# Attention queries laid out by residue, scores as half-height products, and a residual added by transposes

## The edit

A core's own 128 queries are put in the order of their residue modulo 4, 32 queries each. A query of one residue sees, of the far 768 keys, only the 192 of the same residue, so a head's softmax and turns work on the 256 near keys and 256 columns for the far ones: 192 of them the group's keys, the other 64 masked. Two groups have the mask in front and two behind, so that the turned blocks fall in place; GpSimd clears the far part of the turned probabilities, and three ScalarE copies put the blocks back in the order of tokens. The bias of every head comes from memory in full (448 columns a head, eight heads) once the values are done, in place of a first bias and a step. Keys and queries keep high and low parts in tensors of their own; a pair's scores are three products per half and head on 64 rows, the two heads on different row halves and score tensors. The halo's scores are eight products as before. The projection tiles of the stage have two banks, the turns one bank. The order of the stage is new: both heads' scores of a pair come together. q and b tiles leave out two columns, and the residual is added by transposes.

```diff
 def mixer_steps(NJ):
...
+    conv = [("p", what, j) for j in range(NJ) for what in "cub"]
+    for j in range(NJ):
+        a, b = 2 * j, 2 * j + 1
+        steps.append(("qk", j))
+        if j == 0:
+            steps.append(("qkh",))
+        if j == 1:
+            steps.append(("tph",))
+        steps += [conv.pop(0), ("exp", a)]
+        if j >= 1:
+            steps.append(("pv", j - 1))
+        steps += [("exp", b), ("soft", a)]
+        if j == 0:
+            steps.append(("softh",))
+        steps += [conv.pop(0), ("soft", b)]
+        if j >= 1:
+            steps += [("as", j - 1), ("cst", j - 1)]
+        steps.append(("tp", a))
+        if j == 0:
+            steps.append(conv.pop(0))
+        steps += [conv.pop(0) if j < NJ - 1 else ("outA", 0), ("tp", b)]
+    return steps + [("cst", NJ - 1), ("outA", 1), ("pv", NJ - 1), ("outA", 2), ("as", NJ - 1)] + [("outA", d) for d in range(3, OUT_EARLY)]
...
 def ring_banks(uses):
...
+        banks = (2, 3, 4, 5) if use[0] == "K" or use[:2] == ("p", "q") else (4, 5) if use[0] in ("p", "cst") else range(6)
...
         def _(sp):
...
+            sp.wait_ge(v_full, NT)
             sp.dma_start(bias[:], bias_d).then_inc(bias_in, 16)
-            sp.dma_start(half_log[:], half_log_d).then_inc(log_in, 16)
...
         def _(pool):
...
+            pool.wait_ge(ring_full, number["K", NJ - 1, 1] + 1)
+            for h in range(HEADS):
+                pool.memset(probT[:, h, 0:FAR_TILES, HALO:OWN], 0.0).then_inc(probT_zeroed, 1)
...
         def _(act):
...
-                    for h in (2 * j, 2 * j + 1):
-                        staged = k_stage[own(h), n % 2, :]
-                        act.activation(half(k_parts[own(h), h, :], hf), staged, ACT.Copy).then_inc(k_hi_made, 1)
+                    act.activation(half(k_hi[:, j, :], hf), k_stage[:, n % 2, :], ACT.Copy).then_inc(k_hi_made, 1)
...
+                    act.wait_ge(probT_zeroed, h + 1)
+                    act.activation(probT[:, h, FAR_TILES:NT, HALO:OWN].rearrange("p c (i g) -> p c g i", g=GROUPS),
+                                   turn[:, 0:NEAR].rearrange("p (c g i) -> p c g i", c=NEAR // P, g=GROUPS), ACT.Copy)
+                    for chunk in range(2):
+                        ins = act.activation(far_turned(h, chunk),
+                                             turn[:, NEAR + chunk * P:NEAR + (chunk + 1) * P].rearrange("p (a b i) -> p a b i", a=2, b=2),
+                                             ACT.Copy)
+                    ins.then_inc(turn_drained, 1)
...
         def _(dve):
...
+                    dve.tensor_tensor(half(k_lo[:, j, :], hf), k_stage[:, n % 2, :], half(k_hi[:, j, :], hf).bitcast(F32),
+                                      ALU.subtract).then_inc(k_split, 1)
...
+                        dve.tensor_tensor_reduce(logit[:, slot, 0:NEAR], scores[h % 2][:, S - NEAR:S], bias[:, h, 0:NEAR],
+                                                 1.0, -3e38, ALU.add, ALU.max, m_near[:, h:h + 1])
+                        for g in range(GROUPS):
+                            rows = group_rows(g)
+                            ins = dve.tensor_tensor_reduce(logit[rows, slot, far_place(g)], scores[h % 2][rows, g * FAR:(g + 1) * FAR],
+                                                           bias[rows, h, NEAR:SEEN], 1.0, -3e38, ALU.add, ALU.max, m_far[rows, h:h + 1])
...
         def _(pe):
...
-                        for hf in range(2):
-                            pe.matmul(half(score, hf), q_hi[:, unit, HALO:OWN], half(k_parts[:, unit, :], hf), start=True, stop=False)
-                            ins = pe.matmul(half(score, hf), q_lo[:, unit, HALO:OWN], half(k_parts[:, unit, :], hf),
-                                            start=False, stop=True)
+                    for hf in range(2):
+                        for n, (queries, keys) in enumerate(((q_hi, k_hi), (q_hi, k_lo), (q_lo, k_hi))):
+                            for h in (2 * j, 2 * j + 1):
+                                ins = pe.matmul(half(scores[h % 2], hf), queries[own(h), j, HALO:OWN], half(keys[own(h), j, :], hf),
+                                                start=n == 0, stop=n == 2)
...
+                elif s[0] == "qkh":
+                    v_bank_free(pe, 7)
+                    pe.wait_ge(q_split, NJ)
+                    pe.wait_ge(k_split, 2 * NJ)
...
+                    tokens = slice(0 if s[1] in "cu" else HALO, WIDE)
...
-                        pe.matmul(down_banks[d // 4][:, at:at + P], xm[:, d, HALO:OWN], ident[:, :], start=False, stop=False)
+                        pe.matmul(down_banks[d // 4][:, at:at + P], xm[:, d, HALO:OWN], ident[:, :], start=False, stop=False, is_transpose=True)
```

More of the change, by code:

```diff
@@ L40 @@
 X_RING, WV_RING, WK_RING, PROB_RING, A_RING, WD_RING = 3, 3, 2, 3, 4, 4
-OUT_EARLY = 5
+GROUPS = 4
+NEAR = 2 * P
+OUT_EARLY = 6
 PLAIN = 2
@@ L46 @@
 SPLIT_LAG = 1
-HALO_AT = 2
 FIRST = 256
 WARM_UP = 12
[L52 to L60, removed]
 def key_order(S):
-    far = S - 2 * P
-    return [4 * m + g for g in range(4) for m in range(far // 4)] + list(range(far, S))
+    far = S - NEAR
+    return [GROUPS * m + g for g in range(GROUPS) for m in range(far // GROUPS)] + list(range(far, S))
 def mixer_steps(NJ):
@@ L80, in mixer_steps @@
             steps.append(("p", "q", j))
[L81 to L100, removed]
@@ L110, in out_steps, with out_order @@
+    return steps + [("cst", NJ - 1), ("outA", 1), ("pv", NJ - 1), ("outA", 2), ("as", NJ - 1)] + [("outA", d) for d in range(3, OUT_EARLY)]
+def out_order(d, NJ, KT):
+    first = list(range(NJ, KT - 1)) + list(range(NJ - 2))
+    rest = [NJ - 2, KT - 1]
+    return (first, rest + [NJ - 1]) if d == 0 else (first + rest, [NJ - 1])
 def out_steps(KT):
@@ L136, in ring_banks, with build_program @@
 def ring_banks(uses):
-    first_out = next(n for n, use in enumerate(uses) if use[0] == "out")
-    last = {2: -3, 3: -2, 4: -1}
+    last = {}
     plan = {}
     for n, use in enumerate(uses):
[L143 to L148, removed]
+        banks = (2, 3, 4, 5) if use[0] == "K" or use[:2] == ("p", "q") else (4, 5) if use[0] in ("p", "cst") else range(6)
+        if use[0] == "out" and use[1] < 4:
+            plan[use] = (use[1], "scores")
+        else:
+            bank = min(banks, key=lambda b: last.get(b, -1))
+            plan[use] = (bank, last.get(bank))
+        last[plan[use][0]] = n
     return plan
-def build_program(nc, head_d, xt, xo, wv, wk, wa, wb, wd, params_d, gf, bias_d, half_log_d, halo_bias_d, out):
+def build_program(nc, head_d, xt, xo, wv, wk, wa, wb, wd, params_d, gf, bias_d, halo_bias_d, out):
     KT, _, S = xt.shape
@@ L172, in build_program @@
     a_order = {(what, j): n for n, (what, j) in enumerate((w, j) for w in "qcub" for j in range(NJ))}
-    tps = [s for s in mix_steps if s[0] == "tp"]
+    tps = [s for s in mix_steps if s[0] in ("tp", "tph")]
     tp_number = {s: n for n, s in enumerate(tps)}
-    units = score_units(NJ)
-    place = {unit: n for n, unit in enumerate(units)}
-    UNITS, HEADS = len(units), 2 * NJ
+    HEADS = 2 * NJ
+    FAR = (S - NEAR) // GROUPS
+    SEEN = NEAR + FAR
+    WIDTH = NEAR + 2 * P
+    FAR_TILES = (S - NEAR) // P
     HALO_ROWS, HALO_LOW = HEADS * HALO, 32
@@ L282, in b_slot @@
             return b_early[:, B_EARLY - 1 - slot] if slot < B_EARLY else b_late[:, slot - B_EARLY]
[L284 to L287, removed]
+        scores = [ctx.enter_context(nc.psum_tensor(f"score{n}", [P, S], F32)) for n in range(2)]
+        rest = [ctx.enter_context(nc.psum_tensor(f"bank{n}", [P, 512], F32)) for n in range(4, 8)]
+        banks = [t[:, n * HALF:(n + 1) * HALF] for t in scores for n in range(2)] + [t[:, :] for t in rest]
+        score = scores[0]
+        turn = banks[6]
         pv_bank = banks[7]
@@ L334, in own, with group_rows, far_place, by_group @@
             return slice(HD, P) if h % 2 else slice(0, HD)
-        def opposite(h):
-            return own(h + 1)
+        def group_rows(g):
+            return slice(g * P // GROUPS, (g + 1) * P // GROUPS)
+        def far_place(g):
+            start = NEAR + g % 2 * (2 * P - FAR)
+            return slice(start, start + FAR)
+        def by_group(t):
+            return t.rearrange("p (i g) -> p g i", g=GROUPS)
+        def far_turned(h, chunk):
+            flat = probT[:, h].rearrange("p t q -> p (t q)")
+            start, pair, odd = chunk * OWN + HALO, 3 * OWN + 2, OWN + 1
+            pairs = flat[:, start:start + 2 * pair].rearrange("p (a r) -> p a r", r=pair)
+            groups = pairs[:, :, 0:2 * odd].rearrange("p a (b s) -> p a b s", s=odd)
+            return groups[:, :, :, 0:P].rearrange("p a b (i f) -> p a b i f", f=GROUPS)[:, :, :, :, 0]
         def v_bank_free(eng, bank):
@@ L553, in _ @@
                 elif s[0] == "tp":
-                    _, unit, hf = s
-                    t = turn[tp_number[s] % 2]
+                    h = s[1]
                     act.wait_ge(turn_full, tp_number[s] + 1)
```

(167 more changed lines are left out.)

140 lines of the change are left out of this document (66 added, 74 removed).

## What the kernel has to compute

```python
h = rmsnorm(x, norm1_g)
q, k, v, b, c, u = split(h @ w_in, 6)                  # 512 columns each
# attention, 8 heads of 64, three dilated causal windows with a slope per head, one softmax:
# token t sees t-128..t; every 4th of t-512..t; every 16th of t-2048..t
attn = group_rmsnorm(dilated_attention(q / 8, k, v), attn_out_g, 8)
y = group_rmsnorm(b * causal_dwconv(c * u, mix_conv_w), conv_out_g, 8)     # width 3
x = x + concat([attn, y]) @ w_out
g, val = split(causal_dwconv(rmsnorm(x, norm2_g) @ ffn_up, ffn_conv_w), 2) # 2816 each, width 3
x = x + (silu(g) * val) @ ffn_down
out = rmsnorm(x, final_norm_g)
```

## The kernel as it stood

| what | value |
|---|---|
| time, median of 3 | 285.62 us (285.59 to 285.82) |
| the profiled execution's own time | 286.07 us |
| its span, slowest core (all cores) | 284.3 us (282.6 to 284.3) |
| busy: PE / PEld / DVE / ACT / POOL | 276.4 / 249.5 / 187.9 / 119.2 / 1.7 us |
| granted TensorE clock, mean of a core | 0.995 to 1.0 |
| HBM read | 57.81 MB |
| the chain that ended last | PE 95%, DMA 2%, ACT 1% |

### One profiled run, no edit

The page is one execution under the profiler, slowest core; times in us unless marked ns, Lnnn a source line. Parts: engine busy times, 40 slices in busy tenths (PEclk is TensorE's granted clock), DMA queues, the critical chain, the costliest instruction groups (busy, mean ns, idle before and its releaser), DMA issues.

```text
span 284.3 us, 4915 instructions; the slowest of 8 cores (282.6 to 284.3 us)
## 1 busy us (share of the span) xinstructions
PE 276.4 (97%) x1910; PEld 249.5 (88%) x1910; DVE 187.9 (66%) x431; ACT 119.2 (42%) x226; POOL 1.7 (1%) x12
## 2 busy tenths in 40 slices
PE   8899999999999999999999999999999999999992
PEld 7688888878888889899989999999999999999981
DVE  2795471477556649697871239997777787777772
ACT  2973451433334332555574354334232332323252
POOL 2000000000000000000000000000000000000000
PEclk9999999999999999999999999999999999999999
DMA  7999974005561928999259599979999999624001
GB/s 195 246 291 254 308 238 115 0 1 121 178 160 61 206 91 222 297 314 339 89 139 236 179 272 304 316 238 327 345 320 344 330 291 330 256 76 143 6 0 74
DMA packets 17046, 58.64 MB, mean 206 GB/s; under 512 B 1904, under 2 KB 2288, under 8 KB 17024
## 3 DMA queue, kind: packets, MB, share of 16 engines
q1 hardware_dynamic: 16736, 57.88, 67.7%
q10 hardware_dynamic: 288, 0.46, 0.4%
HBM read 57.81 MB, written 0.52 MB: 205 GB/s over the span
## 4 chain that ended last, share of the span: by engine, by line
PE 95%; DMA 2%; ACT 1%; issue 0%; DVE 0%; SPq 0%; ACTq 0%
PE bank L942 30%; PE score L942 13%; PE bank L880 9%; PE bank L882 9%; PE bank L881 9%; PE bank L905 4%; PE bank L909 3%; PE bank L906 3%; PE bank L1025 3%; PE bank L1041 3%; DMA x_raw<-in_xt 2%; PE score L1008 1%; PE score L1009 1%; PE score L905 1%; PE score L909 1%; PE score L906 1%
## 5 line engine op out<-in xcount | busy, mean ns | idle before, releaser
L942 PEld LDWEIGHTS bank<-h_own,a_ring 128*128 128x128 f32 x256 | 30.8, 190 | 1.2
L942 PE MATMUL bank<-h_own,a_ring 128*128 128x132 f32 x256 | 30.9, 276 | 0.0
L942 PEld LDWEIGHTS bank<-h_norm,b_early 128*128 128x128 f32 x256 | 30.1, 190 | 0.6
L942 PE MATMUL bank<-h_norm,b_early 128*128 128x130 f32 x256 | 30.6, 274 | 0.0
L519 ACT ACTIVATE act_z<-z_g 128x128 f32<-128x128 f32 x22 | 6.8, 309 | 49.4 <-DVE z_g L694 49.4
L647 DVE TENSOR_TENSOR wd_lo<-wd_raw,wd_hi 128x1024 fp32r<-128x1024 f32 x21 | 25.6, 1218 | 0.0
L880 PE MATMUL bank<-h_hi,wk_hi 128*128 128x512 f32 x64 | 25.3, 395 | 0.0
L881 PE MATMUL bank<-h_lo,wk_hi 128*128 128x512 f32 x64 | 24.9, 390 | 0.0
L882 PE MATMUL bank<-h_hi,wk_lo 128*128 128x512 f32 x64 | 24.9, 389 | 0.0
L486 ACT ACTIVATE wd_hi<-wd_raw 128x1024 fp32r<-128x1024 f32 x22 | 23.0, 1044 | 0.0
L942 PE MATMUL score<-h_norm,b_early 128*128 128x130 f32 x192 | 22.9, 274 | 0.0
(11 more groups left out here) (182 smaller groups left out, 513.1 us busy)
## 6 DMA issues: line engine op xcount, KB each, us to landing
b_early<-in_wb SPq DMA_DIRECT2D x40, 512.0 KB, 11.6
wd_raw<-in_wd SPq DMA_DIRECT2D x22, 512.0 KB, 12.0
a_ring<-in_wa SPq DMA_DIRECT2D x16, 512.0 KB, 9.8
b_late<-in_wb SPq DMA_DIRECT2D x12, 512.0 KB, 13.3
x_raw<-in_xt SPq DMA_DIRECT2D x7, 512.0 KB, 6.1
wk_raw<-in_wk SPq DMA_DIRECT2D x4, 512.0 KB, 7.3
wv_raw<-in_wv SPq DMA_DIRECT2D x7, 256.0 KB, 5.9
x_own<-in_xo SPq DMA_DIRECT2D x1, 528.0 KB, 9.1
```

Of the source, the lines that this page charges most:

```text
L942: ins = pe.matmul(p, tile[:, k, :], rhs(k), start=first and k == ks[0], stop=last and k == ks[-1])
```

## On the chip

The kernel now needs 2.0% more time.

| what | before | after |
|---|---|---|
| time, median | 285.68 us (5 runs, 285.59 to 285.82) | 291.97 us (5 runs, 291.44 to 311.55) |
| ratio of the times, after to before | | 1.0202 (1.0182 to 1.0221) |
| span of the slowest core | 284.3 us | 289.7 us |
| granted clock, mean of a core | 0.995 to 1.0 | 0.987 to 0.999 |

The change makes the kernel slower by about 6 us.

A forecast was written before the change was run, and what follows sets the result against it. The prediction took TensorE to bound the kernel, its attention-stage work standing back to back. Savings of 6.4 us less 3.4 us coming back made net 3 us: 282.6 us, range 279.8 to 285.4.

The forecast's parts named there:

- What TensorE sheds: Attention stage and residual: fewer transposes save 3.5 us, residual by transposes 0.9, half-height scores 1.9, narrower tiles 0.1.
- the forecast's 6.4 us: Total TensorE time to be saved by transposes, residual, scores and narrower q and b tiles: 6.4 us.
- The start of the stage: Attention stage's beginning: the halo product waits some 0.9 us for the key split, the first transpose another 2 us.
- Later pairs fit: VectorE needs about 8.5 us of a 10 us pair: Attention stage after its start: VectorE's work fits within each later pair of heads, with no added time counted.
- The last pair's wait: End of the attention stage: the last pair's single turning bank and the cst product add 0.5 us.
- The way to the other side: Scores: row halves don't overlap, costing 11.1 us, and the waits stand, giving 288.2 us; chance of slower 0.13.
- the forecast had 3.4: Attention stage: total time to come back through waits at its start and in the last pair, 3.4 us.

The follow-up runs named there:

- the first interleaved order: The change's arithmetic, stage reordered: one head's logits at a time, a pair's turns after the next pair's scores; 286.7 us, ratio 1.0029 to the kernel before.

## Looking back

### Why the prediction was wrong

The forecast was 282.6 us, 3 us faster; the kernel measured 291.97 us, 6 us slower. The main cause is the new order of the attention stage: it ties each pair of heads into one chain through three engines. With the same arithmetic in a second interleaved order, where a pair's turns (the transposes of its probabilities) come behind the scores of the next pair, the kernel took 282.87 us, 9.1 us less than the change as made.

- What TensorE sheds was right. Four transposes a head take 0.44 us where eight took 0.87. A pair's scores take 1.40 us for twelve half-height products, as two row halves run together at 0.233 us. The residual takes 0.87 us where it took 1.78, and put alone into the kernel before it gave 0.85 us. As prices of TensorE's work the forecast's 6.4 us stand; as time no run gave all of them, and the best order tried gave 3.0.
- The start of the stage was right too. The score products of the halo (the two queries ahead of a core's own) were to wait 0.9 us until VectorE had split the last keys; TensorE stood from 104.87 to 105.70. The first turn was to wait 2 us; it waited 2.1.
- The step that failed is "Later pairs fit: VectorE needs about 8.5 us of a 10 us pair", which put the waits of the later pairs at nothing. It compares busy times, and there VectorE had room, 7.4 us busy in a pair; but a pair took 12.24 us. Latency sets it (u, b and c are the projection tiles that fill the stage): logits of both heads, u tile drained, y (the convolution's result) started, exponential, scaling, b tile drained, c tile into the bank that comes free, the first turn's copies behind ScalarE's norm steps, second turn, next scores. In that list every engine waits for another, so a table of busy shares shows no bottleneck: VectorE was at 61% in such a pair, ScalarE at 45%. The softmax of one pair overlaps nothing of the next pair's, since the next scores stand behind the last turn in TensorE's program. Moving ScalarE's exponential ahead of the copy that starts y took only 0.41 us off a pair; the interleaved order took 1.45, to 10.79 us, with VectorE busy for the same 7.4 us.
- The last pair's wait was put at 0.5 us. The first output tile alone waited 1.8 us for the convolution's part of the mixer.
- The clock was not in the forecast. The wait of 2.0 to 2.1 us ahead of the first turn was followed on six of the eight cores by 3.4 us at half the granted clock, and the 1.8 us wait in the output tile on two; the slowest core had both, 1.7 us lost each time. Filling these two waits with products whose results nobody uses took the kernel to 289.5 to 290.1 us, some 2 us back.
- The way to the other side that the forecast named, row halves that don't overlap, did not happen. The time ended there by another way.

A ledger for the slowest core, from the start of the last key product to that of the residual: 82.9 us before, 90.3 after, 7.4 more although TensorE had 5.4 us less to do there (3.5 in transposes, 1.9 in scores). So 12.8 us came back, where the forecast had 3.4. Of these, 0.8 is the halo's wait, 2.2 the gap before the first turn, 4.5 two pairs at 12.24 in place of 10.0, 1.8 the wait in the output tile and 3.4 two slow stretches; they make 12.7. Smaller gaps, which either kernel has between its steps, are left out on both sides.

That the second interleaved order came within 0.3 us of the forecast's 282.6 is chance. The forecast lost 3.4 us, 2.9 of it at the start of the stage; that order lost 1.1 us in other waits and some 0.8 us in each pair beyond its bare work.

Left open: the interleaved pair's 10.79 us against 10.0 of bare work. Scores cost 1.59 there, the turn after them 0.59 and the two statistics 0.87 together, with no wait in the list. The Trainium skill says, in TensorEngine Tiling (Array Packing) under Key Properties, that a change of tiling mode drains the engine; the step behind a pair's half-height scores, which starts 0.32 us after their last product where it started 0.24 us after full-height scores before, agrees with it. The first score product does not tell: it takes 0.33 to 0.35 us, but 0.31 to 0.34 at full height too. Whether the drain is all of the 0.79 us was not tried.

### What to carry to other kernels

Where one engine is fed back to back, check a new order by following one item around the loop, with every engine's program order and every bank's next user, and compare that latency with the engine's work in the loop; busy shares say nothing of it. A step that only shares an engine with the one that is waited for belongs behind it in that engine's list: with ScalarE's copies of both turns ahead of the next exponentials, the halo's turn waited 0.4 us in place of 2.2. Judge a change of arithmetic and a change of order apart: here the first was worth 3.0 us in the best order tried, and the order it came with cost 9.1.

### What the runs showed of the hardware

- Two products of 64 rows on different row halves, with outputs in different banks, start in pairs every 0.233 us at 512 columns, the price of one product of 128 rows.
- A float32 transpose of 128 x 128 takes one pass of about 0.11 us also as an accumulating step into a bank that products of another kind write; a float32 product with the identity takes two.
- A fused add and maximum over 192 columns on 32 rows took 0.35 us. On 128 rows it took 0.42 us for 256 columns and 1.22 for 1,024; a straight line through these two gives 0.35 for 192, so fewer rows saved VectorE nothing. Four such steps cost more than the far columns they stand for (768 columns at the old 1.22 us for 1,024 would be 0.9 us; the four take 1.5).
- Single waits of TensorE of 1.8 to 2.2 us were followed on some cores, not on all, by half the granted clock for 3.4 us, though the engine was busy again by then. The wait ahead of the first turn was followed by it on six of eight cores in the change, and on four with ScalarE's exponential moved ahead; the wait in the first output tile on two and five; the wait of the halo's turn in the first interleaved order on six. What tells the other cores apart, whose waits were the same, is open.
